# Output stage: router logits from the residual rows, and the first expert's weight chunks issued one per tile

**Profile.** The page is one execution under the profiler, slowest core; times in us unless marked ns, Lnnn a source line. Parts: engine busy times, 40 slices in busy tenths (PEclk is TensorE's granted clock), DMA queues, the critical chain, the costliest instruction groups (busy, mean ns, idle before and its releaser), DMA issues.

```text
span 1412.1 us, 17987 instructions
## 1 busy us (share of the span) xinstructions
PE 1244.7 (88%) x6136; PEld 1016.4 (72%) x6136; DVE 846.0 (60%) x1063; ACT 708.0 (50%) x816; POOL 353.7 (25%) x374
## 2 busy tenths in 40 slices
PE   5899999996499999668992899999999999999993
PEld 3677777785378888557882688887777777777872
DVE  4233334433634444343557588888888888888871
ACT  4233444433532332131122677777776777777761
POOL 1221111110123334110223133333233333323320
PEclk9999999998699999679995899999999999999996
DMA  7111111001722221048323599999999999999971
GB/s 251 49 38 38 38 38 38 9 1 62 256 94 82 75 68 45 23 147 321 123 89 106 215 366 374 367 367 356 360 365 348 352 362 364 360 363 363 357 262 20
DMA packets 60801, 279.32 MB, mean 198 GB/s; under 512 B 15040, under 2 KB 16848, under 8 KB 36176
## 3 DMA queue, kind: packets, MB, share of 16 engines
q1 hardware_dynamic: 51024, 261.85, 49.6%
q0 software_dynamic: 9728, 16.82, 4.8%
HBM read 265.75 MB, written 29.65 MB: 209 GB/s over the span
## 4 chain that ended last, share of the span: by engine, by line
DMA 24%; PE 17%; DVE 7%; issue 4%; ACT 3%; POOL 0%; SPq 0%; DVEq 0%; POOLq 0%; ACTq 0%
DMA weights_raw<-w_gate_dram 22%; PE pair L98 5%; PE pair L99 5%; PE pair L100 5%; DVE expert_l L1614 4%; DVE e_xtl L1830 2%; ACT e_xth L1729 2%; PE pair L1351 1%; DMA o_m<-mix_dram 1%; PE bank L1386 1%; DMA e_xg<-hn_dram,e_ix 1%; PE pair L1775 1%; ACT expert_h L1610 0%; DMA row_dram<-o_pair,o_dest 0%; DMA e_ident<-ident_dram 0%
## 5 line engine op out<-in xcount | busy, mean ns | idle before, releaser
L1614 DVE TENSOR_TENSOR expert_l<-weights_raw,expert_h 128x2048 fp32r<-128x2048 f32 x192 | 429.0, 2285 | 25.4 <-ACT expert_h L1610 24.9
L1610 ACT ACTIVATE expert_h<-weights_raw 128x2048 fp32r<-128x2048 f32 x192 | 365.7, 1913 | 126.7 <-DMA weights_raw<-w_gate_dram 77.4
L98 PE MATMUL pair<-expert_h,e_xth 128*128 128x512 f32 x512 | 208.7, 408 | 20.5 <-DVE e_xtl L1830 20.5
L100 PE MATMUL pair<-expert_h,e_xtl 128*128 128x512 f32 x512 | 204.2, 399 | 0.0
L99 PE MATMUL pair<-expert_l,e_xth 128*128 128x512 f32 x512 | 203.9, 398 | 0.0
L98 PEld LDWEIGHTS pair<-expert_h,e_xth 128*128 128x128 f32 x512 | 97.5, 190 | 50.7 <-issue 24.7
L1705 POOL DMA_INDIRECT out_dram<-e_y,e_ix_y x32 | 96.3, 3009 | 143.8 <-ACT e_y L1739 143.8
L100 PEld LDWEIGHTS pair<-expert_h,e_xtl 128*128 128x128 f32 x512 | 97.2, 190 | 23.3
L99 PEld LDWEIGHTS pair<-expert_l,e_xth 128*128 128x128 f32 x512 | 97.5, 190 | 20.9
L98 PE MATMUL pair<-expert_h,e_hth 128*128 128x512 f32 x256 | 103.7, 405 | 7.6 <-DVE e_htl L1834 7.6
L98 PE MATMUL bank<-a_wh,a_xth 128*128 128x512 f32 x192 | 86.0, 448 | 17.8 <-DVE a_wl L183 15.9
(11 more groups left out here) (268 smaller groups left out, 2288.3 us busy)
## 6 DMA issues: line engine op xcount, KB each, us to landing
weights_raw<-w_gate_dram SPq DMA_DIRECT2D x64, 1024.0 KB, 12.5
weights_raw<-w_up_dram SPq DMA_DIRECT2D x64, 1024.0 KB, 12.9
weights_raw<-w_down_dram SPq DMA_DIRECT2D x64, 1024.0 KB, 13.1
a_raw<-w_in_dram SPq DMA_DIRECT2D x8, 768.0 KB, 5.5
weights_raw<-w_in_dram SPq DMA_DIRECT2D x8, 640.0 KB, 5.3
a_xt<-x_turned_dram SPq DMA_DIRECT2D x8, 512.0 KB, 3.8
a_x<-x_dram SPq DMA_DIRECT2D x8, 512.0 KB, 4.6
b_xt<-x_turned_dram SPq DMA_DIRECT2D x8, 512.0 KB, 3.4
```

Source lines behind the costliest of these rows:

```text
L98: pe.matmul(out, ah, bh, start=first, stop=False, skip_group_check=True)
L100: return pe.matmul(out, al, bh, start=False, stop=last, skip_group_check=True)
L1610: act.activation(self.part(self.h, j), self.part(self.raw, j), ACT.Copy).then_inc(self.hi[j], 1)
L1614: eng.tensor_tensor(self.part(self.l, j), self.part(self.raw, j), self.part(self.h, j).bitcast(F32), ALU.subtract).then_inc(self.lo[j], 1)
```

**Timings so far.**

| what | value |
| --- | --- |
| time before, median of 3 | 1410.4 us |
| the profiled execution | 1413.9 us, span 1412.1 us |
| PE busy / DVE busy / ACT busy / POOL busy | 1244.7 / 846.0 / 708.0 / 353.7 us |
| mean granted TensorE clock | 0.936 of full speed |
| chain that ended last, largest shares | DMA 24%, PE 17%, DVE 7% |
| of it, loads of expert weights | 22% |

**Task.**

```python
h = x + jnp.concatenate([out_a, out_b, out_c], axis=-1) @ w_out      # (1024, 1024)
hn = rms_norm(h, ffn_norm_g)                                         # h * rsqrt(mean(h*h) + EPS) * g
...
g_prob = softmax(hn @ w_router_group + b_router_group)               # 4 groups
e_logits = hn @ w_router_expert + b_router_expert                    # 32 experts, top 2 inside the best group
...
out = h + sum over the 2 chosen experts of weight * (silu(hn @ w_gate[e]) * (hn @ w_up[e])) @ w_down[e]
```

**Patch.** Three things. The router weights are multiplied once by ffn_norm_g (`wg`), TensorE transposes the residual rows `h` instead of the normed rows, and r is applied to the logits on VectorE. On TensorE the transposes and the ranks stand between the two half products, the logits behind the second; on VectorE, `logit` and `select` of the tile before stand right behind the residual, `place` runs one tile later instead of two, and so does the scatter. SyncE issues the six 1 MB chunks of expert 0 in tiles 1 to 6, one in each, instead of all in tile 1.

```diff
--- before.py
+++ after.py
@@ -1175,7 +1175,7 @@
     if True:
         Wh, Wl = o_["wh"], o_["wl"]
         t_ = lambda name, shape, dt=F32: sbuf(nc, st, "o_" + name, shape, dt)
-        wr = t_("wr", [P, KD, NLG])
+        wr, wg, gk = t_("wr", [P, KD, NLG]), t_("wg", [P, KD, NLG]), t_("gk", [P, KD])
         B = 2
         mx, xb, mTh, mTl = o_["m"], o_["x"], o_["mth"], o_["mtl"]
         h, hn = o_["h"], o_["hn"]
@@ -1200,7 +1200,7 @@
         dest, pair = t_("dest", [P, NT, 2], U32), t_("pair", [P, NT, 2, 2], I32)
         blank = t_("blank", [P, PLACES, 2], I32)
         s_ = lambda name: c.sem("o_" + name)
-        const_in, wr_in, pool_set, ident_in = map(s_, ("const_in", "wr_in", "pool_set", "ident_in"))
+        const_in, wr_in, wg_set, pool_set, ident_in = map(s_, ("const_in", "wr_in", "wg_set", "pool_set", "ident_in"))
         m_in, x_in, h_out, hn_out = ([s_(f"{n}{b}") for b in range(B)] for n in ("m_in", "x_in", "h_out", "hn_out"))
         xt_done, xt_hi, xt_lo, ht_done, nt_done = map(s_, ("xt_done", "xt_hi", "xt_lo", "ht_done", "nt_done"))
         y_done, h_done = s_("y_done"), s_("h_done")
@@ -1236,6 +1236,7 @@
             sp.dma_start(ident[:], d["ident"]).then_inc(ident_in, 16)
             sp.dma_start(wr[:, :, 0:NG], rows(d["w_router_group"], KD)).then_inc(wr_in, 16)
             sp.dma_start(wr[:, :, NG:NLG], rows(d["w_router_expert"], KD)).then_inc(wr_in, 16)
+            sp.dma_start(gk[:], d["ffn_norm_g"].rearrange("(p k) -> p k", k=KD)).then_inc(wr_in, 16)
             load_m(1)
             sp.dma_start(gf[:], d["ffn_norm_g"].partition_broadcast(P)).then_inc(const_in, 16)
             sp.dma_start(br[:, 0:NG], d["b_router_group"].partition_broadcast(P)).then_inc(const_in, 16)
@@ -1252,8 +1253,8 @@
                     load_m(t + B)
                 if t == 1:
                     sp.wait_ge(w_lo, KD)
-                    for j in X.CHUNKS:
-                        X.load(sp, 0, j)
+                if 1 <= t <= len(X.CHUNKS):
+                    X.load(sp, 0, X.CHUNKS[t - 1])
                 sp.wait_ge(h_done, 2 * (t + 1))
 
                 sp.dma_start(d["out"][t * P:(t + 1) * P, :], h[:, t % B, :]).then_inc(h_out[t % B], 16)
@@ -1291,9 +1292,9 @@
                 pool.tensor_tensor(r[:, t:t + 1], ms[:, t:t + 1], mhalf[:], ALU.pow).then_inc(r_done, 1)
                 if t == 0:
                     pool.wait_ge(blank_out, 16)
-                if t >= 3:
-                    scatter(t - 3)
-            for t in range(NT - 3, NT):
+                if t >= 2:
+                    scatter(t - 2)
+            for t in range(NT - 2, NT):
                 scatter(t)
             pool.wait_ge(ids_in, 16)
             for b in range(B):
@@ -1371,11 +1372,11 @@
                                  k == 0, k == KD - 1)
                 mm.then_inc(y_done, 1)
 
-            def turn_normed(t):
-                pe.wait_ge(hn_done, t + 1)
+            def turn_h(t):
+                pe.wait_ge(h_done, 2 * (t + 1))
                 if t:
                     pe.wait_ge(nt_done, t)
-                turn(HT, hn[:, t % B, :], ht_done)
+                turn(HT, h[:, t % B, :], ht_done)
 
             def logits(t):
                 pe.wait_ge(nt_done, t + 1)
@@ -1383,7 +1384,7 @@
                     pe.wait_ge(lg_done, t)
                 for k in range(KD):
                     m = slice(k * P, (k + 1) * P)
-                    mm = pe.matmul(LG[:, 0:NLG], nT[:, m], wr[:, k, :], start=k == 0, stop=k == KD - 1)
+                    mm = pe.matmul(LG[:, 0:NLG], nT[:, m], wg[:, k, :], start=k == 0, stop=k == KD - 1)
                 mm.then_inc(lg_full, 1)
 
             def ranks(t):
@@ -1403,21 +1404,18 @@
             w_out(0, 0)
             turn_mixed(1)
             w_out(0, 1)
-            pe.wait_ge(wr_in, 32)
+            pe.wait_ge(wg_set, 1)
             for t in range(NT):
                 if t + 2 < NT:
                     turn_mixed(t + 2)
                 if t + 1 < NT:
                     w_out(t + 1, 0)
-                if t >= 2:
-                    ranks(t - 2)
-                if t:
-                    logits(t - 1)
+                turn_h(t)
+                if t:
+                    ranks(t - 1)
                 if t + 1 < NT:
                     w_out(t + 1, 1)
-                turn_normed(t)
-            logits(NT - 1)
-            ranks(NT - 2)
+                logits(t)
             ranks(NT - 1)
 
         @block.vector
@@ -1434,6 +1432,7 @@
 
                         dve.wait_ge(h_out[t % B], loads(t - B))
                         dve.wait_ge(hn_done, t - B + 1)
+                        dve.wait_ge(ht_done, t - B + 1)
                 cols = slice(512 * half, 512 * half + 512)
                 dve.tensor_tensor(h[:, t % B, cols], Y[:, cols], xb[:, t % B, cols], ALU.add).then_inc(h_done, 1)
 
@@ -1448,6 +1447,8 @@
                 split(k)
             mixed(1)
             residual(0, 0)
+            dve.wait_ge(wr_in, 48)
+            dve.tensor_tensor(wg[:], wr[:], wide(gk[:], NLG), ALU.mult).then_inc(wg_set, 1)
             dve.wait_ge(const_in, CONSTS)
             own = Steps(dve, own_s)
             own(dve.memset(g8[:], NEG))
@@ -1458,7 +1459,8 @@
 
             def logit(t):
                 dve.wait_ge(lg_full, t + 1)
-                dve.tensor_tensor(lg[:, t, :], LG[:, 0:NLG], br[:], ALU.add).then_inc(lg_done, 1)
+                dve.wait_ge(r_done, t + 1)
+                dve.scalar_tensor_tensor(lg[:, t, :], LG[:, 0:NLG], r[:, t:t + 1], br[:], ALU.mult, ALU.add).then_inc(lg_done, 1)
                 dve.wait_ge(lg_done, t + 1)
 
             def select(t):
@@ -1508,24 +1510,21 @@
 
             for t in range(NT):
                 residual(t, 1)
+                if t:
+                    logit(t - 1)
+                    select(t - 1)
                 if t + B < NT:
                     mixed(t + B)
                 dve.wait_ge(r_done, t + 1)
                 if t >= B:
                     dve.wait_ge(hn_out[t % B], loads(t - B))
-                    dve.wait_ge(ht_done, t - B + 1)
                 dve.scalar_tensor_tensor(hn[:, t % B, :], h[:, t % B, :], r[:, t:t + 1], gf[:], ALU.mult, ALU.mult).then_inc(hn_done, 1)
                 if t + 1 < NT:
                     residual(t + 1, 0)
                 if t:
-                    logit(t - 1)
-                if t >= 2:
-                    place(t - 2)
-                if t:
-                    select(t - 1)
+                    place(t - 1)
             logit(NT - 1)
             select(NT - 1)
-            place(NT - 2)
             place(NT - 1)
             own(dve.tensor_copy(counts[:], RK[:, NE:2 * NE]))
 
```

**After the run.** Run time went down by 0.65%.

| | before | after |
| --- | --- | --- |
| median of 7 runs | 1412.25 us (1409.41 to 1414.04) | 1402.76 us (1398.06 to 1406.13) |
| ratio, 95% interval | | 0.9935 (0.9915 to 0.9956) |
| profiled execution, time / span | 1413.9 / 1412.1 us | 1402.76 / 1401.0 us |
| mean granted TensorE clock | 0.936 | 0.938 |

The kernel is 0.65% faster, about 9 us. I had forecast 1396 us, and 1392 to 1402 in 8 of 10 cases.

A forecast was written before the change was run, and what follows sets the result against it. The prediction took TensorE to bound the middle of the output stage, 15 us per tile, except at a late load and the tail. Gains of 5.3 + 2.6 + 6.6 = 14.5 us gave 1396 us, 1392 to 1402 in 8 of 10 cases.

The forecast's parts named there:

- the main cause: Middle of the output stage: the late load of a mixed tile no longer idles TensorE, 5.3 us gained, plus 2.6 us of clock.
- How the load was held up: Mixed tile's load, 13.94 us: it shares the queues with six 1 MB chunks issued right behind; with one, 5 us estimated.
- 5.3 + 2.6 = 7.9: Between 646 and 662 us TensorE no longer waits, 5.3 us; over the next 9 us its clock stays 1.00, 2.6 us.
- the tail behind the last tile: After the last tile: the last logits end 3.9 us earlier and one place call moves into idle time, 2.7 us; together 6.6.
- The place of tile 6, moved ahead of the last select: Tail on VectorE: one of two calls of place moves ahead of the last select into time that was idle, 2.7 us gained.
- The last logits were to end 3.9 us earlier: Tail: transposes from the residual skip squares, scale and norm; logits wait only for ranks of tile 6, ending about 746.
- Passing on to the end: Expert stage: starts 14.5 us earlier, its loads hang on splits that move along, so nearly all reaches the end.
- The side that I feared: Full tiles: VectorE's serial order overruns 15 us by 3 us in six tiles, 18 us lost, 1414 us; held unlikely, slower 0.03.

**Why the prediction was right or wrong.**

**The direction and the main cause held.** The forecast was 14.5 us gained; measured were 9.5 us between the medians (1412.25 to 1402.76 us, ratio 0.9935, interval 0.9915 to 0.9956). The main cause is the input tile that came late behind the first expert's weights: in the kernel before, TensorE stood idle 5.33 us for it in the middle of the output stage and then ran at a clock of 0.71 for 9 us. With the six 1 MB chunks issued one per tile as the only change, both were gone and the kernel took 1404.48 us against 1412.57, ratio 0.9943 (0.9920 to 0.9967), which can't be told from the whole change. In the trace that part shortens the stage by 8.64 us, of which the idle time is 5.33 and the slow clock 2.73 (a tile of 17.71 us that is now 14.98); I had forecast 5.3 + 2.6 = 7.9.

**How the load was held up was told wrongly, and it didn't change the sum.** I said that the load shares the queues with six chunks issued right behind it. The trace has the chunks issued at 635.2 to 638.2 us and the load at 647.57. In the same trace the load of the tile before, with the six chunks right behind it, landed in 4.6 us. With all six issued right behind the load that had stalled, it landed in 5.6 us, where loads with one chunk or none behind them took 4.1 to 6.0; the next load, 13.5 us behind the first chunk, took 12.02 us, and 3.23 us of idle time came back one tile later. So a load waits for what was issued ahead of it, even many microseconds ahead. The Trainium skill has the rule on the page "DMA: Bandwidth & Descriptors", section "Queues, rings and completion order": on each engine the descriptors of a ring are consumed in ring order. Load and chunks are all issued by SyncE. By that rule chunks issued behind a load don't delay it, and chunks issued ahead of it do; the traces agree, with 4.6 and 5.6 us for the one and 13.94 and 12.02 us for the other.

**The step that failed is the tail behind the last tile: 6.6 us forecast, 1.0 us measured.** With the chunks spread in both kernels, the old order of the router work reached the last scatter 141.26 us after the stage's first transposes and the new order 140.22 (1.3 us apart if counted from the stage's second transposes). The new order is the one of this change: router logits from the residual rows, the transposes and ranks between the half products, and the place one tile earlier. Both terms of the 6.6 us were too large.

- The place of tile 6, moved ahead of the last select, was to bring 2.7 us. The way from the last logits to the last scatter went from 10.31 to 9.92 us: 0.39 us. Putting that place back alone made it 10.29. The 2.7 us had not been lost time: while VectorE did that place, TensorE made the ranks of tile 7, four pairs of small matmuls at the low clock. With it gone VectorE waits 2.01 us for them, and from its step on the last logits to the last step of select it is 3.52 us where it was 3.17. That this wait is on the path was shown by taking two of the four pairs out of it, which brought 0.86 us.
- The last logits were to end 3.9 us earlier than the rest of the kernel had moved. They ended 0.65 us earlier. The last half product itself ended 1.5 us later from the stage's start (120.40 against 118.88): the transposes of tile 6 and the ranks of tile 5 now stand ahead of it, 1.3 us of work that my sum left out, and the stage's start took 0.3 us more. Behind it the last logits ended 2.2 us sooner (9.90 us against 12.07), no more, since they wait for the ranks of tile 6 and these for its select, which I named: they start 6.3 us after the last half product and take 3.61 us at a clock of 0.50. More would hardly have helped: with the logits put ahead of those ranks they ended 3.7 us earlier and the last scatter came no earlier against the last half product (19.97 us against 19.82), though the place of tile 6 then waited 0.69 us for its ranks. VectorE's row of select, norm, place and select sets the tail, and it is as long as it was, 11.75 us (733.20 to 744.95) against 11.52 (741.80 to 753.32); the place in it is that of tile 6 now and was that of tile 5.

**The parts overlap.** The router's order alone, with the chunks in one burst, shortened the stage by 4.24 us, partly since it puts 2.1 us more of TensorE work ahead of the late tile (idle 3.18 us in place of 5.33). With the stall gone that part of its gain has nothing left to fill: 8.64 + 4.24 alone, 9.68 us together. That accounts for 2.15 of the 3.20 us of overlap; the other 1.0 us lies in the tail, and its cause stays open.

**Passing on to the end held, within a microsecond or so.** By the ratios the whole change gained 9.2 us, the chunks spread alone 8.1, the router's order alone 4.5 and the burst one tile later 2.4; in their traces the experts' first transposes came 8.6, 8.2, 3.6 and 2.3 us earlier, counted from the stage's first transposes. A single trace says less: the experts' part took 631.2 to 634.3 us from its first transposes in the eight traces, shortest in that of after and longest in that of before. Of the 9.68 us, 8.62 reach the experts' first transposes: the way there from the last scatter was 17.59 us in the trace of before and 18.65 in that of after, 18.06 to 19.07 in the six others, so about a microsecond may be lost there or before's trace is a short one. That isn't settled.

**The side that I feared didn't come.** I had priced at 1414 us that VectorE, with select ahead of its other work, would need more than the 15 us of a tile. It doesn't: the logits of successive tiles are 14.95 us apart (642.63, 657.58), with no wait of TensorE.

**The number.** 1396 against 1402.76 us is 6.8 us: 1.9 of them because I counted from 1410.4 us, the median of three runs, where seven gave 1412.25; the other 5.0 are 14.5 forecast against 9.5 gained. In the traces the tail fell 5.6 us short of its 6.6, and the stall and its slow clock brought 0.7 us more than their 7.9. The time lies 0.8 us above the range that I gave.

**What to carry to other kernels.**

Look for a long burst of prefetch in the issuing queue ahead of a small load that work waits for, well ahead too: its price here was 8.6 us, and moving the burst as a whole only moved the stall. Before counting a step as removed from a serial tail, look at what other engines do while it runs: its time is gained only down to the next wait, here 0.4 of 2.7 us. And don't add up the gains of two parts where one fills the stall that the other removes.

**What the runs showed of the hardware.**

From the first chunk's issue to the landing of the load that stalled it was 26.3 us in the kernel before, with DMA at a share of 1.00 and 391 GB/s all that time (635.0 to 661.5 us), and 25.5 us with the burst one tile later.

The same code ahead of the stage began it at 606.34 to 612.50 us in eight traces. A single time therefore can't show an effect of a microsecond, while lengths inside the stage could: the way from the last logits to the last scatter was 10.31, 10.31, 10.30 and 10.29 us in the four kernels with both places at the end, and 9.92 and 9.91 us in the two with the change's order.
